# Layer 1's recurrence with two buffer sets per lane, its preparation between the steps, products in opposite tiles, and modulation chunks moved

## The diff under test

Each lane of the recurrence gets two sets of decayed queries, turned keys, masked products, states and decays, and the preparation is cut into pieces: piece i of the next head stands behind step i of the present one. Decayed queries are no longer padded with zeros, so a step's product with the state fills 64 columns of the array, the two lanes in opposite halves; the updates of both lanes stand next to each other. Of layer 1's modulation 4 chunks stay in the attention, 2 in the routing that follows, and 4 go behind layer 0's experts; the loads of gla_w_in start after the readback. At the start x and ctx are loaded after the first chunk, and the statistics and the normalized rows of the first norm are made in phase 0. GpSimd clears the buffers of masked products. Removed lines of the recurrence are left out of the diff.

```diff
@@ -142,11 +142,12 @@
         plan = [(("ada", 0, c), c) for c in range(4)]
         plan += [(("win", c), c % 2) for c in range(5)]
-        plan += [(("ada", l, c), 5 if l == 0 or c % 2 == 0 else 1) for l in range(2) for c in range(12) if (0, 3) < (l, c) < (1, 8)]
+        plan += [(("ada", l, c), 5 if l == 0 or c % 2 == 0 else 1) for l in range(2) for c in range(12) if (0, 3) < (l, c) < (1, 4)]
         plan += [(("wout", 0, h), s) for h, s in enumerate((2, 5))]
-        plan += [(("ada", 1, 8 + h), s) for h, s in enumerate((2, 5))]
+        plan += [(("ada", 1, 4 + h), s) for h, s in enumerate((2, 5))]
         plan += [(("moe", 0, e, s), s) for e in range(E) for s in range(SLOTS)]
-        plan += [(("gla", c), 3 + c % 3) for c in range(6)]
+        plan += [(("ada", 1, 6 + h), h) for h in range(4)]
+        plan += [(("gla", c), 3 + (c + 1) % 3) for c in range(6)]
         plan += [(("wout", 1, h), s) for h, s in enumerate((5, 3))]
         plan += [(("ada", 1, 10 + h), s) for h, s in enumerate((5, 3))]
         plan += [(("moe", 1, e, s), s) for e in range(E) for s in range(SLOTS)]
...
@@ -323,13 +324,14 @@
         ada_at = {(0, i): [x] for i, x in enumerate(ada_steps(0, (0, 1)))}
         ada_at |= {(2, 2 * i + 1): [x] for i, x in enumerate(ada_steps(0, (2, 3, 4, 5)))}
         ada_pieces, ada_rest = [], list(range(1, 16, 2)) + list(range(16, 48))
-        for what, l, i in ada_steps(1, range(4)):
+        for what, l, i in ada_steps(1, range(2)):
             for piece in range(4 if what == "chunk" else 1):
                 at = ada_rest.pop(0)
                 ada_pieces.append((at, what, l, i, piece))
             ada_at[(3, at)] = [(what, l, i)]
-        ada_at |= {("route", 0, i): [x] for i, x in enumerate(ada_steps(1, (4,)))}
+        ada_at |= {("route", 0, i): [x] for i, x in enumerate(ada_steps(1, (2,)))}
+        ada_at |= {("readback", i): [x] for i, x in enumerate(ada_steps(1, (3, 4)))}
         ada_at |= {("route", 1, i): [x] for i, x in enumerate(ada_steps(1, (5,)))}
         ADA_ROWS = MROW[0:ADA_R, 1, :]
...
@@ -420,16 +422,16 @@
         OT = RING[:, 4, :].rearrange("p (k t) -> p k t", k=KD)
         gates = [(d, j) for d in range(2) for j in range(G_H)]
+        ring345 = RING[:, 3:6, :].rearrange("p s n -> p (s n)")
         def lane(d):
-            r = RING[:, 3 + d, :]
-            return named(QZ=r[:, 0:1024], TMP=r[:, 1024:1792], KI=r[:, 1792:2304], KS=r[:, 2304:3072],
-                         AT=r[:, 3072:3584], S=r[:, 3584:4096].rearrange("p (b e) -> p b e", b=2),
-                         DEC=STAT[:, 80 + 8 * d:88 + 8 * d],
-                         qz=lambda t, eo: r[:, (2 * t + eo) * P:(2 * t + eo + 1) * P],
-                         qview=lambda t: r[:, 2 * t * P:2 * t * P + 384].rearrange("p (e x) -> p e x", e=2)[:, :, 0:CHUNK])
+            r = ring345[:, 5888 * d:5888 * (d + 1)]
+            sets = [named(Q=r[:, at:at + 512], KS=r[:, at + 512:at + 1280], AT=r[:, at + 1280:at + 1792],
+                          S=r[:, at + 1792:at + 2304].rearrange("p (b e) -> p b e", b=2),
+                          DEC=STAT[:, 160 + 16 * p + 8 * d:168 + 16 * p + 8 * d]) for p, at in enumerate((1280, 3584))]
+            return named(TMP=r[:, 0:768], KI=r[:, 768:1280], of=lambda h: sets[h % 2])
         lanes = [lane(0), lane(1)]
...
@@ -509,12 +511,11 @@
                      slot(("win", c))[:, :, 0:hi - lo])
             load_ada(0, 0)
-            sp.wait_ge(consts_loaded, ACT_CONSTS)
-            load_ada(0, 1)
-            for c in range(2, 4):
-                load_ada(0, c)
             sp.dma_start(H[:, 0:LT, :], A["x"][0].rearrange("(t p) d -> p t d", p=P)).then_inc(h_loaded, 16)
             sp.dma_start(H[:, LT:TT, :], A["ctx"][0].rearrange("(t p) d -> p t d", p=P)).then_inc(h_loaded, 16)
+            for c in range(1, 4):
+                load_ada(0, c)
+            sp.wait_ge(slot_full[place[("ada", 0, 3)][0]], 16)
             for c in (0, 1):
                 load_win(c)
@@ -525,7 +526,7 @@
             load_ada(1, 0)
-            for c in range(1, 7):
+            for c in range(1, 4):
                 load_ada(1, c)
@@ -535,19 +536,18 @@
                 sp.dma_start(dst[a * HD:(a + 1) * HD],
                              A["attn_w_out"][0][a * 256:(a + 1) * 256, :].rearrange("(j p) n -> p j n", p=HD)
                              ).then_inc(arrived, 16)
-            load_ada(1, 7)
             load(("wout", 0, 1), A["attn_w_out"][0][512:1024, :].rearrange("(k p) n -> p k n", p=P),
                  slot(("wout", 0, 1), 4))
             load_experts(0, [(s, {0: lambda: sp.wait_ge(att.biased, B_H * LT),
                                   3: lambda: after_phase(4),
-                                  2: lambda: [load_ada(1, c) for c in (8, 9)]}.get(s, lambda: None)) for s in (0, 1, 3, 4, 2, 5)])
+                                  2: lambda: [load_ada(1, c) for c in (4, 5)]}.get(s, lambda: None)) for s in (0, 1, 3, 4, 2, 5)])
             w = A["gla_w_in"][0].rearrange("(p k) n -> p k n", p=P)
+            for c in range(6, 10):
+                load_ada(1, c)
+            sp.wait_ge(moe[0].readback0, 16)
+            sp.wait_ge(moe[0].readback1, 16)
             for c in range(6):
                 load(("gla", c), w[:, :, c * BW:(c + 1) * BW])
-                if c == 0:
-                    sp.wait_ge(moe[0].readback0, 16)
-                    sp.wait_ge(moe[0].readback1, 16)
             after_phase(11)
             for h in range(2):
...
@@ -956,6 +956,8 @@
             begin(pe, "pe", 6)
             experts(0)
+            for i in range(6):
+                ada(("readback", i))
             end(pe, "pe")
             begin(pe, "pe", 7)
             end(pe, "pe")
...
@@ -1018,61 +1020,81 @@
             end(pe, "pe")
             begin(pe, "pe", 10)
+            def turn_keys(h, d):
+                n = 2 * h + d
+                pe.wait_ge(gs.kst, n + 1)
+                if d:
+                    pe.wait_ge(gs.kst_out, n)
+                elif h:
+                    pe.wait_ge(gs.s0_out, 2 * h)
+                for t in range(TT):
+                    last = nc.tensor.transpose(bank(4 + t // 4)[:, (t % 4) * P:(t % 4 + 1) * P],
+                                               lanes[d].TMP[:, t * P:(t + 1) * P], ident)
+                last.then_inc(gs.kturned, 1)
+            def inner(h, d):
+                n, R = 2 * h + d, lanes[d].of(h)
+                pe.wait_ge(gs.qdec, n + 1)
+                pe.wait_ge(gs.kinv, n + 1)
+                if n:
+                    pe.wait_ge(gs.a_out, n)
+                for t in range(LT):
+                    last = mm(bank(6)[:, t * P:(t + 1) * P], lanes[d].KI[:, t * P:(t + 1) * P], R.Q[:, t * P:(t + 1) * P],
+                              start=True, stop=True)
+                last.then_inc(gs.a_done, 1)
+            def context_state(h, d):
+                n, R = 2 * h + d, lanes[d].of(h)
+                pe.wait_ge(gs.kst_out, n + 1)
+                if not d and h:
+                    pe.wait_ge(gs.s0_out, n - 1)
+                for i in range(CT):
+                    last = mm(bank((7, 4)[d])[:, 0:G_DV], R.KS[:, (LT + i) * P:(LT + i + 1) * P],
+                              GV[:, LT + i, h * G_DV:(h + 1) * G_DV], start=(i == 0), stop=(i == CT - 1))
+                last.then_inc(gs.s0, 1)
+            pieces = {3: ((turn_keys, 0), (inner, 0)), 4: ((turn_keys, 1),), 5: ((context_state, 0), (inner, 1)),
+                      6: ((context_state, 1),)}
+            def prepare(h, i):
+                for piece, d in pieces.get(i, ()):
+                    piece(h, d)
+            for i in range(8):
+                prepare(0, i)
             for h in range(G_H):
...
                 for i in range(2 * LT):
...
+                    chunks = (i, 2 * LT - 1 - i)
+                    if i == 0:
+                        pe.wait_ge(gs.s0_out, 2 * h + 2)
+                    if i < 2 * LT - 1:
+                        for d, c in enumerate(chunks):
+                            half = slice((c % 2) * CHUNK, (c % 2 + 1) * CHUNK)
+                            if i:
+                                pe.wait_ge(gs.state, lane_state(h, d, i - 1))
+                            mm(bank(2 + d)[:, 0:G_DV], lanes[d].of(h).KS[half, (c // 2) * P:(c // 2 + 1) * P],
+                               GV[half, c // 2, h * G_DV:(h + 1) * G_DV], start=True, stop=True).then_inc(gs.upd, 1)
+                    if i % 2 == 0:
+                        for d, c in enumerate(chunks):
+                            pe.wait_ge(gs.a_out, 2 * h + d + 1)
+                            if h or i:
+                                pe.wait_ge(gs.o_out, lane_o(h, d, i // 2) - 2)
+                            mm(bank(d)[:, 0:G_DV], lanes[d].of(h).AT[:, (c // 2) * P:(c // 2 + 1) * P],
+                               GV[:, c // 2, h * G_DV:(h + 1) * G_DV], start=True, stop=False)
+                    for d, c in enumerate(chunks):
                         if i:
```

(135 more changed lines are left out.)

83 lines of the change are left out of this document (removed).

## What the kernel has to compute

```python
def gla_chunked(q, k, v, g, s0):          # 8 chunks of 64 tokens, dk 128, dv 256
    cum = jnp.cumsum(gc, axis=3)
    cum_last = cum[:, :, :, -1:, :]
    q_dec = qc * jnp.exp(cum)
    k_inv = kc * jnp.exp(-cum)
    k_state = kc * jnp.exp(cum_last - cum)
    a_intra = jnp.where(mask, jnp.einsum('nbhid,nbhjd->nbhij', q_dec, k_inv), 0.0)
    o_intra = jnp.einsum('nbhij,nbhje->nbhie', a_intra, vc)
    def step(s, xs):
        q_d, k_s, v_c, c_last = xs
        o_inter = jnp.einsum('bhid,bhde->bhie', q_d, s)
        s = s * jnp.swapaxes(jnp.exp(c_last), -1, -2) + jnp.einsum('bhjd,bhje->bhde', k_s, v_c)
        return s, o_inter
...
# in gla_mixer, for layer 1: both directions start from the context's final state
    s_f = gla_final_state(ck, cv, cgf)
    s_b = gla_final_state(flip(ck), flip(cv), flip(cgb))
    o_f, _ = gla_chunked(q, k, v, gf, s_f)
    o_b, _ = gla_chunked(flip(q), flip(k), flip(v), flip(gb), s_b)
...
# in reference, for every layer
    m = jnp.split((s_lat @ ada_w[layer] + ada_b[layer])[:, None, :], 6, axis=-1)
    u = rms_norm(h, norm1_g[layer]) * (1 + m[1]) + m[0]
```

## Baseline

| what | before |
|---|---|
| timed runs, median | 2330.85 us |
| profiled execution, its own time | 2326.78 us |
| its span | 2324.6 us |
| TensorE busy | 1999.7 us (86%) |
| VectorE busy | 1054.7 us (45%) |
| ScalarE busy | 871.0 us (37%) |
| chain that ended last, by engine | PE 22%, DMA 18%, DVE 3%, ACT 1% |

### Profiler output for the unedited kernel

How to read it: one execution, slowest core, us unless ns; L and a number is a source line. 1 busy time by engine, 2 the same in 40 slices (tenths; PEclk the granted TensorE clock), 3 DMA queues, 4 the chain that set the end, 5 groups by cost and what they waited for, 6 DMA issues and landing times. The chain is left out here.

```text
span 2324.6 us, 24540 instructions
## 1 busy us (share of the span) xinstructions
PE 1999.7 (86%) x8712; PEld 1085.6 (47%) x8712; DVE 1054.7 (45%) x1702; ACT 871.0 (37%) x1433; POOL 229.8 (10%) x236
## 2 busy tenths in 40 slices
PE   3999989989869999999994999967887887777776
PEld 1444456454546767667663444434543322222222
DVE  0532146661479999999994114045425110011101
ACT  2212145561258888888884226112122100000000
POOL 2000010000001222132220000010000000000000
PEclk8999999999989999999997999988998899999999
DMA  9233402432459999999976111000026899999997
GB/s 329 57 109 128 144 1 73 144 115 104 181 216 342 380 369 378 380 370 382 373 270 225 60 37 37 0 0 0 1 109 260 325 399 412 405 405 404 407 412 294
DMA packets 79504, 525.15 MB, mean 226 GB/s; under 512 B 7025, under 2 KB 8080, under 8 KB 54864
## 3 DMA queue, kind: packets, MB, share of 16 engines
q1 hardware_dynamic: 66976, 486.55, 53.5%
q0 software_dynamic: 10960, 36.86, 5.9%
q10 hardware_dynamic: 1504, 0.87, 0.1%
HBM read 503.29 MB, written 20.99 MB: 226 GB/s over the span
## 5 line engine op out<-in xcount | busy, mean ns | idle before, releaser
L1252 DVE TENSOR_TENSOR WSPLIT<-RING,WSPLIT 128x1024 fp32r<-128x1024 f32 x384 | 448.4, 1217 | 37.1 <-ACT WSPLIT L1668 35.8
L1668 ACT ACTIVATE WSPLIT<-RING 128x1024 fp32r<-128x1024 f32 x384 | 399.2, 1061 | 97.6 <-PE PS L699 87.9
L699 PE MATMUL PS<-WSPLIT,XSPLIT 128*96 128x512 f32 x1536 | 368.0, 397 | 7.6 <-issue 4.4
L749 PE MATMUL PS<-RING,XR 128*64 128x512 f32 x1024 | 252.0, 645 | 80.1 <-DMA RING<-in_moe_w_up 39.0
L699 PEld LDWEIGHTS PS<-WSPLIT,XSPLIT 128*96 128x96 f32 x1536 | 247.0, 163 | 116.0 <-DVE WSPLIT L1252 9.7
L836 PE MATMUL PS<-RING,UT 128*128 128x512 f32 (+1 forms) x480 | 191.2, 552 | 3.7 <-issue 1.9
L749 PEld LDWEIGHTS PS<-RING,XR 128*64 128x64 f32 x1024 | 74.2, 147 | 246.8 <-issue 131.0
L699 PE MATMUL PS<-WSPLIT,HSPLIT 128*96 128x512 f32 x768 | 185.2, 397 | 4.3 <-DVE WSPLIT L1252 4.3
L1305 DVE TENSOR_TENSOR XR<-XR,PS 128x512 f32<-128x512 f32 x16 | 11.0, 688 | 318.8 <-PE PS L749 318.8
L699 PEld LDWEIGHTS PS<-WSPLIT,HSPLIT 128*96 128x96 f32 x768 | 123.8, 163 | 62.8 <-DVE WSPLIT L1252 7.0
L1012 PE MATMUL PS<-RING,UT 128*128 128x512 f32 x320 | 140.2, 596 | 1.2 <-issue 0.8
(11 more groups left out here) (245 smaller groups left out, 2286.1 us busy)
## 6 DMA issues: line engine op xcount, KB each, us to landing
RING<-in_moe_w_gate SPq DMA_DIRECT2D x64, 2048.0 KB, 12.7
RING<-in_moe_w_up SPq DMA_DIRECT2D x64, 2048.0 KB, 13.5
RING<-in_moe_w_down SPq DMA_DIRECT2D x64, 2048.0 KB, 10.4
RING<-in_ada_w SPq DMA_DIRECT2D x24, 2048.0 KB, 9.8
RING<-in_gla_w_in SPq DMA_DIRECT2D x6, 2048.0 KB, 8.3
RING<-in_attn_w_in SPq DMA_DIRECT2D x4, 2048.0 KB, 13.8
xhat<-XR POOLq DMA_DIRECT2D x10, 512.0 KB, 16.5
RING<-in_gla_w_out SPq DMA_DIRECT2D x2, 2048.0 KB, 10.7
```

What stands on the lines that cost most here:

```text
L699: last = mm(bank(out + nn)[0:NPAD, :], X[:, x_part, kk, :], w[:, w_part, nn * BW:(nn + 1) * BW], start=(kk == 0 and x_part + w_part == 0), ...
L749: last = mm(o.rearrange("p (x k) -> p x k", k=4), X, w.rearrange("p (x k) -> p x k", k=KD)[:, :, 4 * nn:4 * nn + 4], start=(kk == 0), stop ...
L1252: v.tensor_tensor(w[:, 1], RING[:, sl, k * D:(k + 1) * D], w[:, 0].bitcast(F32), ALU.subtract).then_inc(slot_free[sl] if k == 3 else s.low, 1)
L1668: a(WSPLIT[:, buffer_of(e, i), 0], RING[:, sl, k * D:(k + 1) * D], ACT.Copy).then_inc(s.high, 1)
```

## Measured

Faster: a run takes 3.0% less time than it did.

The changed kernel took 2260.78 us, the median of 4 runs (2260.59 to 2264.85), against 2331.8 us before (4 runs, 2330.33 to 2333.78): a ratio of 0.9702, 95% interval [0.9686, 0.9717], or about 70 us less. The time lies in the forecast range, 5 us above the forecast of 2256 us. The profiled execution took 2260.59 us, its span is 2258.7 us.

What follows compares the result with a forecast made beforehand. The prediction took VectorE, with 20.2 us of work, as the floor of a recurrence head after the change. Gains of 57 (recurrence) + 11 (attention) + 8 (start) - 1 (readback) = 75 us gave 2256 us, range 2236 to 2276.

Steps and rivals of the forecast that it cites:

- the recurrence of layer 1: Layer 1's recurrence, which nothing overlaps: claimed to fall from 167 us to 109.5 us, a gain of 57 us.
- steps and preparation used the engines in turn: Each recurrence head before the change: 39.8 us, about 23 us of steps, then about 17 us of preparation.
- the products of the two lanes would overlap in opposite tiles: Recurrence steps: TensorE's work, 22.0 us a head before, shrinks through overlap and decayed queries without zero padding.
- VectorE becomes the floor of a head: Recurrence head with interleaved preparation: VectorE's 9.6 + 10.6 = 20.2 us of work sets the least time.
- forecast of 23.5 us a head: Recurrence: each of three heads with preparation between its steps takes 23.5 us, against 39.8 us before.
- the strongest way to the other side: Engines wait at every interleaved piece, heads keep 39.8 us, layer 0's end slips 25 us: about 2337 us; slower 0.02.
- The first preparation, forecast at 21 us: Start of layer 1's recurrence: the first head's preparation stays exposed and takes 21 us.
- The sum of 109.5 us for the recurrence: Layer 1's recurrence: 21 + 3 x 23.5 + 16 + 2 = 109.5 us instead of 167.
- the 2 us of ends: Layer 1's recurrence: 2 us added for its ends, beside the first preparation and the four heads.
- The attention, forecast at 11 us: Attention loses 4 of 8 modulation chunks, 17 us of TensorE pieces; 11 us counted, since part covers softmax waits.
- The start, forecast at 8 us: Kernel start: statistics and normalized rows made while modulation arrives; 8 us gained of 15.7 us before the first projection.
- The readback, forecast at 1 us lost: Readback wait with TensorE idle: four moved modulation chunks may delay it by 1 or 2 us; 1 us subtracted.

## Review

### Why the prediction was right in its sum, and where its steps were wrong

The kernel became 70 us faster (0.9702) where 75 us were forecast.

**The main cause: the recurrence of layer 1, 60.9 us of the gain.** It took 166.3 us and takes 105.4; 57 us were forecast. With the new recurrence put alone into the kernel before, the kernel took 2272.0 us against 2328.4 beside it, and the recurrence 105.8 us. Two steps of the forecast were right here: that steps and preparation used the engines in turn, and that the products of the two lanes would overlap in opposite tiles. Its parts, each shown by a kernel that lacks it: with the preparation back between heads the recurrence took 16.5 us more; with the products made over the full array, one lane after the other, 30.7 us more; with both undone it took 151.8 us, still 14.5 us less than before, most of it because a preparation that stands alone now takes 12.4 us and not 17.4. The forecast had nothing for this last part. The larger part is thus not the interleaving but the step itself, which fell from 22.4 us a head to about 15: a decayed query was padded to 128 columns, and the update of one lane used half of the rows, so the products of the two lanes ran one after the other, at 0.59 to 0.70 us each; in opposite halves and next to each other a pair takes 0.65 to 0.70 us. What the halves and the order are worth alone was not tried. The Trainium skill, page "TensorEngine Tiling (Array Packing)", section "Key Properties", says that different tiles can load weights and multiply in parallel; the trace agrees, with 0.70 us for the two lanes' updates where one lane's alone took as long.

**That VectorE becomes the floor of a head, with 20.2 us of work: wrong.** TensorE bounds the interleaved head: it is busy in 19.5 to 21.0 us of 21.3 to 22.8, VectorE in 16.7 to 17.5. When the products could not overlap, the head grew to 29.2 us with TensorE busy in 27.7 of them, which a floor on VectorE would have hidden. The forecast of 23.5 us a head came out near 22.2 by luck in the choice of the engine: the floor added busy times of the old preparation, and the new one costs VectorE less (9.0 us in the kernel with preparation between heads, against 10.6 in the window before). What the forecast named as the strongest way to the other side, that TensorE and VectorE wait for one another at every interleaved piece, is small: in 70 us with all of the interleaved heads TensorE waited 5.8 us for VectorE, 4.4 of them in three waits of 1.47 us.

**The first preparation, forecast at 21 us, took 24.5** (from the last projection at 1518.7 us to the first step at 1543.2). It is slowed by GpSimd, which multiplies the output gate beside it: VectorE's product of 128 x 512 took 2.86 us there and 0.68 without GpSimd's products, and the recurrence fell by 8.8 us when they were left out. Before the change GpSimd multiplied there too, but it caught less of VectorE's work: two products of 128 x 256 took 5.00 us together and 0.88 later in the same trace, and a copy 1.07 us and not 0.16, about 5 us in all. Now GpSimd clears the buffers first (1.91 us), VectorE no longer does, and four VectorE instructions lose 8.5 us. So this term missed for a cost that the forecast put at nothing, and by these two traces the change made it larger. The sum of 109.5 us for the recurrence (measured 105.4) still held, because the three heads took 66.7 us and not 70.5, the last one 14.2 and not 16, and the 2 us of ends did not come.

**The attention, forecast at 11 us, gave 9.7.** The pieces were on TensorE's path, but less came back than the 17 us of pieces that were moved away. In one stretch of the attention a round took 23.9 us with six pieces, or with five and a group of transposes (439.7 to 463.7, and to 487.6), and takes 20.5 on average without them (439.4 to 459.8, and to 480.5). These lines stand at the start of such a round, the first three of the kernel before, the last three of the changed one:

```profile
439.74 1.09 PE L893 MATMUL PS<-CONST,XR 128*128 128x128 f32 x8 [1.04 <-DVE XR L1420]
...
440.76 0.72 PE L875 MATMUL PS<-RING 64*128 64x128 f32 x8
...
441.85 1.09 PE L907 MATMUL PS<-XR 128*64 128x128 f32 x16
...
439.42 1.09 PE L893 MATMUL PS<-CONST,XR 128*128 128x128 f32 x8 [2.02 <-DVE XR L1450]
...
440.44 1.23 PE L875 MATMUL PS<-RING 64*128 64x128 f32 x8
...
442.46 1.78 PE L907 MATMUL PS<-XR 128*64 128x128 f32 x16
```

TensorE's wait for the softmax grew from 1.04 to 2.02 us, and behind the longer wait the granted clock was at its lower level for a while: 0.64 on average from 439.4 to 444.2 us, against 1.00 from 439.7 to 443.9 before. The same work took 4.8 us there and not 3.1. So of the 5.9 us of the six pieces in the first round (0.98 us from the start of a piece to the next product) 1.0 went to the wait and 1.6 to the slower clock, which the forecast had not counted. That the longer wait brought the lower clock is read from the traces and was not tried alone.

**The start, forecast at 8 us, gave 0.2: wrong.** The step said that statistics and normalized rows would be made "while the modulation still arrives". They are, and the stretch from the last modulation vector to the first projection fell from 16.3 us (53.28 to 69.55) to 10.3 (58.99 to 69.31). But the modulation itself ends 5.7 us later, which the forecast left out. The vector before:

```profile
53.28 0.17 DVE L1119 SCALAR_TENSOR_TENSOR ACOL<-MCOL,VCOL 128x16 f32<-128x16 f32 x1
```

With x, ctx and the other chunks issued from 1.5 us on and not behind the constants, the last small vector arrives at 25.9 us and not 16.4, and no product starts before it. Then the second chunk's row waits on ScalarE behind six squares until 41.49 us, although its product ended at 36.4, and its vector on VectorE behind six normalized rows (4.07 us) until 45.71. With the wait for the constants put back ahead of x and ctx the first product started at 16.2 us, the modulation ended at 53.75 us, about where it did before the change, and the first projection started at 64.1 us, 5.2 us earlier than in the changed kernel and 5.5 us earlier than before the change. So the step gives 5.5 us and not 8 where the other loads wait for the constants. Of the 9.7 us won at the first product 4.5 were lost again before the modulation's end, since the second chunk then arrived at 33.15 us, behind x and ctx (24.71 us before). In the ratio this kernel's gain on the changed one is 3.5 us, inside the intervals.

**The readback, forecast at 1 us lost, lost about 3.7.** From the last gate and up product of layer 0 to the first projection of layer 1 are 68.2 us before and 68.0 with the new recurrence alone, and 71.5 to 71.9 in the kernels with the moved chunks. TensorE was idle there, as forecast, but the DMA engines were not free any more. The last scatter of the experts before the change, and the readback that waits for it:

```profile
1252.73 1.42 POOL L2062 DMA_INDIRECT residual<-XR,IDXS  x1 [6.58 <-DVE XR L1240]
...
1258.19 0.84 POOL L2081 DMA_DIRECT2D H<-residual  x1 [4.05 <-DMA residual<-XR,IDXS]
```

It was done 5.5 us after its issue, while 72 GB/s were moved; now the chunks are still arriving (346 GB/s) and the one issued at 1246.89 is done by 1254.96, 8.1 us. It took 5.7 us with the new recurrence alone, and 8.0 to 8.1 us in the five other kernels with the moved chunks. No kernel had the chunks there without their loads, so that the loads slow the scatter is read from the traces. The remaining 1.1 us stand on both sides of the scatter; 0.6 us is as long as the fourth chunk's row that ScalarE takes between the squares.

Two differences of the profiled run are left out of the sum: the experts of layer 0 took 554.3 us and not 551.5, but the other kernels with the same code have 551.5 to 551.8; and the projections of layer 1 took 1.6 us less than before, which the others do not show either. Neither is put down to the change.

In sum, 60.9 + 9.7 + 0.2 - 3.7 = 67 us; the two profiled spans differ by 65.9 us and the medians by 71. The forecast of 75 us was close in the recurrence and in the attention, and too high by 8 us at the start and by 2 to 3 us at the readback; the 4 us that the recurrence gave beyond its 57 hide part of that.

### What to carry to other kernels

When two engines take turns in an inner loop, look first at what each product uses of the array: here two lanes whose products fit in opposite halves and stand next to each other gave 30 us, and hiding a serial preparation between the steps 16 us. A floor is to be taken from the engine's work after the change, for each engine, and not only for the one that gets the new work. Work moved into an idle stretch also moves its loads and its place in the other engines' order: here a scatter beside the moved loads took 2.6 us longer, and the modulation ended 5.7 us later behind squares, rows and loads that had been moved ahead of it. Work taken out of a busy stretch can return less than its own time: here the wait beside it grew, and the clock fell behind it.

### What the runs showed of the hardware

GpSimd and VectorE stood in each other's way, and not only a little. While GpSimd ran four products of 128 x 1024 (10.31 us in all, 2.6 us each), VectorE's products of 128 x 512 took 2.86 and 2.71 us, one of 128 x 256 took 2.56 and a copy of 128 x 8 took 2.31, against 0.68, 0.69, 0.42 and 0.17 us without them. The Trainium skill, page "SBUF — State Buffer", section "Who interferes with whom", says that a VectorE instruction with two inputs in SBUF contends with a GpSimd instruction that reads SBUF, and that the shared ports are an exclusive lock; the trace agrees for the three products, each of which lasts about as long as one of GpSimd's 2.6 us. The slowed copy has one input; whether it contended itself or only queued behind is not shown.

The granted clock fell within interleaved heads after a short wait, and not each time: behind the wait of 1.47 us for the output bank, three of which are in the trace, it fell to the 1.2 GHz level for a while in the first and third head (means of 0.92 and 0.93 over the head) and stayed at 2.4 GHz in the second (1.00). The four products behind the wait took 1.75, 1.10 and 1.50 us, and the heads 22.7, 21.3 and 22.8 us. In the attention it fell behind all three waits of 2.02 us looked at (0.64 on average over the next 4.8 us), and not behind the wait of 1.04 us in the same place before (1.00). So a wait of 1.5 us was followed by the loss of about another 1.5 us in two of three heads. A kernel without this wait, with the copy ahead of the piece of preparation on VectorE, was not tried.
